# The value projection, two modulation blocks and six score steps placed inside the query/key head pipeline of an eight-core attention and retention kernel

## The chip, the cores and the metric

The program runs on the 8 cores of one Trainium2 chip. Every core executes the same instructions on its own share of the data, and no core waits for another. The metric is the device time in microseconds of the slowest core. TensorE (PE) does matrix products, VectorE (DVE) and ScalarE (ACT) do elementwise work, GpSimd (POOL) does some elementwise work and issues the weight loads, and SyncE (SP) issues the other transfers. Each engine runs its instructions in the order in which they were written, and waits on semaphores for the others.

## The reference: one step of a two-layer backbone

Layer 0 mixes tokens by grouped-query attention, layer 1 by retention; each is followed by a squared-ReLU MLP. Each sub-layer starts with an RMS norm and a shift and scale (the modulation), and ends with a gated residual. Cut to what the change touches:

```python
m = (jax.nn.silu(cond) @ w + b)[:, None, :]      # six parts: shift1, scale1, gate1, shift2, scale2, gate2
hs = modulate(rms_norm(xs, norm_g[i, 0]), ms[0], ms[1])
# attention
qkv = h @ w_qkv                                   # 8 query heads, 2 key heads, 2 value heads of 128
q = rms_norm(q, q_norm); k = rms_norm(k, k_norm)
if use_rope: q = axial_rope(q); k = axial_rope(k)
new_k.append(kp); new_v.append(vp)                # context keys and values are outputs
k_all = jnp.concatenate([cache_k, ks_], axis=1)   # 512 cached + 1024 new
v_all = jnp.concatenate([cache_v, vs], axis=1)
p = softmax(q @ k_all.T * HEAD_DIM ** -0.5); o = p @ v_all
```

A core has 1024 latent tokens of one request and 2 x 256 context tokens: 1536 columns, in three tiles of 512 (t = 0 and 1 latent, with rotary positions; t = 2 context, without).

## The kernel before: tiling, order, queues

**Layout.** Activations are kept transposed, features on the 128 partitions: xT is the fp32 residual, hT the bf16 input of a projection, 8 chunks (kc) by 3 tiles (t). One projection output of 128 x 512 is 8 matmuls over kc into one of the 8 PSUM banks (tensor ps).

**Weights** come in blocks of 128 x 4096 into four slots of wsl. prefetch() issues the next block of a fixed stream on POOL's queue whenever a slot is free; release() frees one. Until attn_hold_off() runs, the stream is held at 7 blocks (four of w_mod, three of wqkv); attn_hold_off() also issues the loads of the cached keys (ckT) and of the cached values (cv, two halves), on POOL's queue as well.

**A modulation block** (mod_blk) is 32 matmuls of 128 x 2 and a small finish on DVE that also releases the slot. With spread=True the matmuls go to the list tiny_q and are dropped in singly between larger matmuls of later steps; drain() issues what is left. There are 24 blocks: 4 at the start, 6 in attention (layer 0, blocks 4 to 9), 12 in the first MLP, 2 in the second.

**The head pipeline** (qk_items) has 30 items, 10 heads by 3 tiles, ordered by tile. An item has five stages: s0 is 8 matmuls (hT with wsl) and a square on ACT; s1 a matmul with ones (the sum of squares, ps<-sqr,onesb) and Ln and Exp on ACT (1/rms); s2 the normalisation on DVE; s3, for t < 2, the rotation matmul (ps<-arena,PTb) and a product with the cosines on POOL; s4 a product with the sines on DVE and a sum, on DVE for even heads and on POOL for odd. pipeline_steps lays step n as s0 of item n, s1 of item n-1, s2 of n-2, s3 of n-3, s4 of n-4. s0 takes PSUM banks from main_ring (0 to 3), s1 and s3 from aux_ring (4 to 7). The table NX adds work after a step: the norm of tile 1 at steps 4 to 9 and of tile 2 at steps 13 to 18 (four steps with two squares each on ACT, then the sum of squares, then 8 products on DVE and 8 scale-and-shift on ACT that write hT), and attn_hold_off at step 19. For a context key item, s2 also writes fp32 keys into P, from where SP stores them (nkT).

**Then** v_proj does all values: 12 groups of 8 matmuls of 128 x 256 (ps<-wsl,hT), copied out by ACT and DVE; the last four go through a staging area in scr, from where SP stores them (nv). After it attention_steps: 104 score steps (two matmuls of 128 x 512 into a pair of banks, one exponential of 128 x 1024 on ACT), and, 6 steps behind, parts of the product with the values (8 matmuls of 128 x 129). The exponentials write 12 buffers of P24 in turn (P_ring). P24 lies over P (buffers 0 to 3), the rotary tables (4 to 7) and scr (8 to 11), so that buffers 0 and 1 also wait for the store of the keys and buffers 8 to 11 for all users of scr.

**After it** come the output projection, the MLP of layer 0 (its modulation blocks are handed to tiny_q by the table extras0), retention, and the second MLP. The change touches nothing there but extras0.

## Time and profile before

| | |
|---|---|
| runs | 1369.76 us median of 3 (1369.71 to 1494.97) |
| the profiled execution | 1370.53 us, span of its slowest core (core 7) 1369.0 us |
| spans of the cores | 1358.6 to 1369.0 us |
| PE busy | 1238.8 us (90%) |
| DVE, ACT, POOL busy | 744.7 us (54%), 553.7 us (40%), 155.7 us (11%) |
| chain that ended last | PE 77%, DVE 7%, DMA 6%, ACT 5%, issue 4% |

Shares are averages over stages with different limits. The part that the change touches is the first 290 us: start and head pipeline to 146 us, value projection to 158 us, attention to 288 us. All times of the profile are microseconds from the first instruction of core 7.

### The profile page before, as it was taken

Reading aid. Unit: us, or ns where it says so; the run is one execution under the profiler, and the core shown is the slowest. Engines: PE = TensorE matmul, PEld = TensorE weight load, DVE = VectorE, ACT = ScalarE, POOL = GpSimd, SP = SyncE. Lnnn points to the kernel's source line nnn. Section 1 sums busy time; section 2 is a strip of 40 time slices with the busy share of each in tenths; the row PEclk is TensorE's granted clock in tenths of the full one; section 3 lists DMA queues with packets and bytes.
Section 4 is the critical chain, followed back from the end, with each engine's and each line's share of the span. In section 5 each row is a group of like instructions: output and inputs, shape, how many; then the busy total and the mean of one; then the engine's idle time right before and its main releaser. Section 6 shows DMA issues by size and latency. Waiting matters only on the chain.

```text
span 1369.0 us, 22039 instructions; the slowest of 8 cores (1358.6 to 1369.0 us)
## 1 busy us (share of the span) xinstructions
PE 1238.8 (90%) x7570; PEld 644.4 (47%) x7570; DVE 744.7 (54%) x1255; ACT 553.7 (40%) x831; POOL 155.7 (11%) x248
## 2 busy tenths in 40 slices
PE   1587789899899999997999989898999999999994
PEld 1232467654344444443455656655434444444443
DVE  3276233346466556663565646464664566655655
ACT  1487589846311221112474545453552111122132
POOL 3154000000000000000004232332000000000000
PEclk9988999999999999998999999999999999999998
DMA  9903513403451355546211222314135233232013
GB/s 180 245 10 58 112 33 74 83 1 78 112 92 32 73 97 108 94 91 105 50 32 30 79 43 66 77 33 89 36 62 106 49 62 55 39 62 48 15 62 123
DMA packets 20700, 99.18 MB, mean 72 GB/s; under 512 B 3184, under 2 KB 6256, under 8 KB 10992
## 3 DMA queue, kind: packets, MB, share of 16 engines
q0 software_dynamic: 11696, 75.01, 30.5%
q1 hardware_dynamic: 8896, 22.77, 4.8%
q8 instruction: 63, 1.03, 0.3%
q14 instruction: 45, 0.37, 0.1%
HBM read 161.24 MB, written 11.53 MB: 126 GB/s over the span
## 4 chain that ended last, share of the span: by engine, by line
PE 77%; DVE 7%; DMA 6%; ACT 5%; issue 4%; POOL 1%; DVEq 0%; ACTq 0%; SPq 0%; POOLq 0%
PE ps L296 76%; ACT arena L307 3%; DMA xT<-xin 2%; DMA wsl<-wqkv 2%; DVE arena L311 1%; ACT hT L307 1%; DVE tmr L311 1%; PE ps L299 1%; DMA nv<-arena 1%; DVE xT L320 1%; DMA wsl<-w 1%; DVE rsr L311 1%; DVE smallt L1225 1%; ACT rsr L307 0%; DVE arena L320 0%
## 5 line engine op out<-in xcount | busy, mean ns | idle before, releaser
L296 PE MATMUL ps<-hT,wsl 128*128 128x512 bf16 x2544 | 587.7, 386 | 25.2 <-ACT hT L307 13.6
L307 ACT ACTIVATE arena<-ps 128x512 f32<-128x512 f32 (+2 forms) x332 | 250.7, 768 | 502.2 <-PE ps L296 487.1
L296 PE MATMUL ps<-arena,wsl 128*128 128x512 bf16 (+1 forms) x1920 | 411.5, 369 | 6.8 <-DMA wsl<-w 5.8
L296 PEld LDWEIGHTS ps<-hT,wsl 128*128 128x128 bf16 x2544 | 249.7, 99 | 328.0 <-issue 54.0
L320 DVE SCALAR_TENSOR_TENSOR xT<-ps,modT,xT 128x512 f32<-128x512 f32 (+1 forms) x392 | 284.7, 738 | 112.8 <-PE ps L296 88.9
L296 PEld LDWEIGHTS ps<-arena,wsl 128*128 128x128 bf16 x1920 | 182.2, 98 | 198.9 <-issue 14.7
L311 DVE TENSOR_TENSOR arena<-arena 128x512 bf16<-128x512 f32 x192 | 132.7, 692 | 218.6 <-ACT arena L307 217.4
L296 PE MATMUL ps<-arena 128*128 128x129 bf16 (+2 forms) x1296 | 143.3, 257 | 19.2 <-DVE hT L326 8.2
L296 PE MATMUL ps<-scT,wsl 128*128 128x2 bf16 x768 | 100.7, 165 | 23.0 <-DMA wsl<-w_mod 18.2
L296 PEld LDWEIGHTS ps<-arena 128*128 128x128 bf16 x1296 | 93.2, 97 | 51.1 <-issue 26.9
L307 ACT ACTIVATE hT<-xT 128x512 bf16<-128x512 f32 (+1 forms) x98 | 56.5, 590 | 102.7 <-DVE xT L320 90.1
L296 PEld LDWEIGHTS ps<-scT,wsl 128*128 128x128 bf16 x768 | 60.1, 97 | 39.4 <-issue 26.7
L110 POOL DMA_DIRECT2D wsl<-w x32 | 17.0, 532 | 449.9 <-PE ps L296 449.6
L296 PE MATMUL ps<-wsl,hT 128*128 128x256 bf16 x480 | 57.8, 277 | 1.5 <-ACT arena L307 1.5
L1225 DVE BATCH_NORM_STATS2 smallt<-ps 128x6 f32<-128x256 f32 x48 | 20.7, 431 | 66.1 <-PE ps L296 63.6
L307 ACT ACTIVATE hT<-tmr,modT,gsT 128x512 bf16<-128x512 f32 x63 | 48.0, 804 | 14.7 <-DVE tmr L311 14.7
L296 PEld LDWEIGHTS ps<-wsl,hT 128*128 128x128 bf16 x480 | 47.5, 100 | 8.9 <-issue 1.8
L296 PE MATMUL ps<-hT,onesb 128*128 128x512 bf16 (+1 forms) x104 | 26.6, 392 | 23.4 <-DVE hT L311 13.4
L307 ACT ACTIVATE arena<-arena 128x512 bf16<-128x512 f32 (+2 forms) x58 | 34.6, 612 | 32.0 <-DVE arena L320 26.1
L311 DVE TENSOR_TENSOR tmr<-xT,rsr 128x512 f32<-128x512 f32 x72 | 46.2, 683 | 1.2 <-ACT hT L307 0.7
L110 POOL DMA_DIRECT2D wsl<-w_mod x24 | 12.9, 542 | 289.3 <-PE ps L296 289.3
L311 POOL TENSOR_TENSOR wsl<-arena 128x512 bf16<-128x512 bf16 x32 | 36.9, 1163 | 52.8 <-DVE arena L311 35.8
(93 smaller groups left out, 665.4 us busy)
## 6 DMA issues: line engine op xcount, KB each, us to landing
wsl<-w POOLq DMA_DIRECT2D x32, 1024.0 KB, 8.6
wsl<-w_mod POOLq DMA_DIRECT2D x24, 1024.0 KB, 9.3
wsl<-wr POOLq DMA_DIRECT2D x8, 1024.0 KB, 9.3
xT<-xin SPq DMA_DIRECT2D x3, 2048.0 KB, 19.0
yT<-xT SPq DMA_DIRECT2D x8, 512.0 KB, 2.8
wsl<-wqkv POOLq DMA_DIRECT2D x3, 1024.0 KB, 25.3
ns<-rsr SPq DMA_DIRECT2D x11, 256.0 KB, 2.2
wsl<-wo POOLq DMA_DIRECT2D x2, 1024.0 KB, 8.9
```

Of the source, the lines that this page charges most:

```text
L110: ins = e.eng.dma_start(out=out, in_=in_)
L296: return S.op("pe", lambda: nc.tensor.matmul(out, lhsT, rhs, start=start, stop=stop), r, w, inc)
L299: return S.op("pe", lambda: nc.tensor.transpose(out, in_, ident), r, w, inc)
L307: return S.op("act", lambda: nc.scalar.activation(out=out, in_=in_, func=func, **kw), r, w)
L311: return S.op(eng, lambda: e.tensor_tensor(out=out, in0=in0, in1=in1, op=op), r, w)
L320: return S.op("dve", lambda: nc.vector.scalar_tensor_tensor(out=out, in0=in0, scalar=scalar, in1=in1, op0=op0, op1=op1), r, w)
L1225: S.op("dve", lambda o_=o_, ih=ih: nc.vector.bn_stats(sm[:, 6 * ih:6 * ih + 6], o_), [b_ps[bk]], [b_small[su]])
```

## The change

The 12 value groups leave the place behind the pipeline and go after steps 9, 10, 11, 12, 14, 15, 16, 18, 20, 21, 22 and 23 of it; their copies are all on DVE, but for the second copy of the last four, which stays on ACT. Their staging moves from scr to maskt. The first two norm steps of tile 1 stay empty, and its squares go by 3, 3 and 2 after steps 6, 7 and 8. attn_hold_off moves from step 19 to step 8, and the two loads of cached values write separate buffers of the dependency tracker, so that the second no longer waits for the first. Modulation blocks 4 and 5 of layer 0 start after steps 12 and 21. s4 stands ahead of s3 in a step. aux_ring has three banks (4 to 6), since bank 7 is the modulation's. After step 23 main_ring becomes banks 4 to 6 and aux_ring bank 7, and after steps 26 to 31 one score step each is issued, on banks 0 to 3. P_ring begins at buffer 4. The slots of wqkv are released after steps 24, 28 and 30. Attention then has modulation blocks 6 to 11, and the first MLP 10 blocks instead of 12.

```diff
@@ -602,9 +602,9 @@
         A["b_scr"] = [S.dma_buf(f"scr{i}") for i in range(4)]
         A["b_ntm"] = [Buf(f"ntm{i}") for i in range(2)]
         A["b_ckb"] = S.dma_buf("ckb")
-        A["b_cvb"] = S.dma_buf("cvb")
-        A["P_ring"] = Ring(range(12)); A["qn_ring"] = Ring(range(4)); A["t1_ring"] = Ring([(tmr[:, 0, :], b_tm[0]), (tmr[:, 1, :], b_tm[1]), (A["t1c"], Buf("t1c"))])
-        A["main_ring"] = Ring([0, 1, 2, 3]); A["aux_ring"] = Ring([4, 5, 6, 7])
+        A["b_cvb"] = S.dma_buf("cvb"); A["b_cvc"] = S.dma_buf("cvc"); A["b_V0"] = Buf("V0")
+        A["P_ring"] = Ring(list(range(4, 12)) + list(range(4))); A["qn_ring"] = Ring(range(4)); A["t1_ring"] = Ring([(tmr[:, 0, :], b_tm[0]), (tmr[:, 1, :], b_tm[1]), (A["t1c"], Buf("t1c"))])
+        A["main_ring"] = Ring([0, 1, 2, 3]); A["aux_ring"] = Ring([4, 5, 6])
         A["ntm_ring"] = Ring([(A["scr"][:, i * 512:(i + 1) * 512], A["b_ntm"][i]) for i in range(2)]
                              + [(maskt[:].rearrange("p a n -> p (a n)")[:, i * 512:(i + 1) * 512], b_early[i]) for i in range(3)])
         A["t2_ring"] = Ring([(tmr[:, 2, :], [b_tm[2]]), (A["P"][:, 4 * 512:6 * 512].bitcast(F32), [A["b_P"][4], A["b_P"][5]])])
@@ -621,8 +621,8 @@
     def attn_cache():
         S.dma("pool", A["kT"][:, :, 0:512], d_ckT[:, :, :], writes=[A["b_kT"][0][0], A["b_kT"][1][0]], chan=A["b_ckb"])
         for hh in range(2):
-            S.dma("pool", A["V"][:, 0:4, hh, 0:128], d_cv[:, hh * 128:(hh + 1) * 128].rearrange("(c p) n -> p c n", p=128), writes=[A["b_V"][0]],
-                  chan=A["b_cvb"])
+            S.dma("pool", A["V"][:, 0:4, hh, 0:128], d_cv[:, hh * 128:(hh + 1) * 128].rearrange("(c p) n -> p c n", p=128),
+                  writes=[A["b_V"][0] if hh else A["b_V0"]], chan=A["b_cvb"] if hh else A["b_cvc"])
 
     def qk_items(blk, heads, is_k):
         items = []
@@ -640,6 +640,8 @@
                     for kc in range(8):
                         mm(ps[:, bk, :], sv[:, kc, oc * 128:(oc + 1) * 128], hT[:, kc, sl], kc == 0, kc == 7,
                            [blk.buf, b_hT[kc][t]], [b_ps[bk]], inc=(kc == 7))
+                        if tiny_q and kc < 7:
+                            tiny_q.pop(0)()
                     u = sq_ring.next()
                     st["sq"] = u
                     act(sqr[:, u, :], ps[:, bk, :], AF.Square, [b_ps[bk]], [b_sq[u]])
@@ -697,23 +699,26 @@
                 items.append([s0, s1, s2, s3, s4, t])
         return items
 
-    def v_proj(blk):
-        ensure(blk)
-        sv = v8(wsl[:, blk.slot, :])
-        nvst = A["scr"][:, 1024:2048].rearrange("p (j c) -> p j c", j=4)
-        for tc in range(12):
+    def v_group(blk, tc):
+        def f():
+            ensure(blk)
+            sv = v8(wsl[:, blk.slot, :])
+            nvst = maskt[:].rearrange("p a n -> p (a n)")[:, 0:1024].rearrange("p (j c) -> p j c", j=4)
             t = tc // 4
-            bk = bank_ring.next()
+            bk = A["aux_ring"].next()
             for kc in range(8):
                 mm(ps[:, bk, 0:256], hT[:, kc, tc * 128:(tc + 1) * 128], sv[:, kc, 256:512], kc == 0, kc == 7,
                    [blk.buf, b_hT[kc][t]], [b_ps[bk]], inc=(kc == 7))
+                if tiny_q and kc < 7:
+                    tiny_q.pop(0)()
             if tc < 8:
-                evac(A["V"][:, 4 + tc, :, 0:128], ps[:, bk, 0:256].rearrange("p (h n) -> p h n", h=2), [b_ps[bk]], [A["b_V"][1 + t]])
-            else:
-                cp("dve", nvst[:, tc - 8, :], ps[:, bk, 0:256], [b_ps[bk]], [A["b_scr"][2], A["b_scr"][3]])
-                cp("act", A["V"][:, 4 + tc, :, 0:128], nvst[:, tc - 8, :].rearrange("p (h n) -> p h n", h=2), [A["b_scr"][2], A["b_scr"][3]], [A["b_V"][3]])
-        if True:
-            S.dma("sp", o_nv.rearrange("(j p) c -> p j c", p=128), nvst, reads=[A["b_scr"][2], A["b_scr"][3]], chan=A["b_scr"][2])
+                cp("dve", A["V"][:, 4 + tc, :, 0:128], ps[:, bk, 0:256].rearrange("p (h n) -> p h n", h=2), [b_ps[bk]], [A["b_V"][1 + t]])
+                return
+            cp("dve", nvst[:, tc - 8, :], ps[:, bk, 0:256], [b_ps[bk]], [b_early[0], b_early[1]])
+            cp("act", A["V"][:, 4 + tc, :, 0:128], nvst[:, tc - 8, :].rearrange("p (h n) -> p h n", h=2), [b_early[0], b_early[1]], [A["b_V"][3]])
+            if tc == 11:
+                S.dma("sp", o_nv.rearrange("(j p) c -> p j c", p=128), nvst, reads=[b_early[0], b_early[1]], chan=A["b_scr"][2])
+        return f
 
     def attention_steps():
         long_ = [dict(h=h, t=t, q0=t * 512, qn=512, kcs=list(range(12))) for t in range(2) for h in range(8)]
@@ -794,7 +799,7 @@
                     kc = it["kcs"][i]
                     p0 = u * 1024 + (i % 2) * 512 + qc * 128
                     mm(ps[:, ob, o0:o0 + 129], A["P24"][:, p0:p0 + 128], A["V"][:, kc, kvh, 0:129], i == 0, i == nk_ - 1,
-                       [vbuf(kc), A["b_V1"], A["b_P24"][2 * u + i % 2]], [b_ps[ob]], inc=(i == nk_ - 1 or x == hi - 1))
+                       [vbuf(kc), A["b_V0"], A["b_V1"], A["b_P24"][2 * u + i % 2]], [b_ps[ob]], inc=(i == nk_ - 1 or x == hi - 1))
                     if tiny_q and x % 4 == 3:
                         tiny_q.pop(0)()
                     if i == nk_ - 1 and qc % 2 == 1:
@@ -1417,18 +1422,39 @@
         for i in range(4):
             NX[b_ + i] = [n0_sq(t, (2 * i, 2 * i + 1), ("act",))]
         NX[b_ + 4] = [n0_stat(t)]
+        if t == 1:
+            NX[b_] = []
+            NX[b_ + 1] = []
+            NX[b_ + 2] = [n0_sq(t, (0, 1, 2), ("act",))]
+            NX[b_ + 3] = [n0_sq(t, (3, 4, 5), ("act",))]
+            NX[b_ + 4] = [n0_sq(t, (6, 7), ("act",)), n0_stat(t)]
         NX[b_ + 5] = [n0_xr(t, (0, 1, 2), ("dve",)), n0_md(t, (0, 1, 2), True), n0_xr(t, (3, 4, 5), ("dve",)), n0_md(t, (3, 4, 5), True),
                       n0_xr(t, (6, 7), ("dve",)), n0_md(t, (6, 7), True)]
-    NX[19] = [attn_hold_off]
-    for s_, cur in enumerate(pipeline_steps([it[:5] for it in qitems], [0, 1, 2, 3, 4])):
+    def rebank():
+        A["main_ring"].items = [4, 5, 6]
+        A["aux_ring"].items = [7]
+        drain()
+    att, att_last = attention_steps()
+    exq = [mod_blk(0, hb, spread=True) for hb in range(4, 4 + 2)]
+    NX.setdefault(8, []).append(attn_hold_off)
+    for i, s_ in enumerate((9, 10, 11, 12, 14, 15, 16, 18, 20, 21, 22, 23)):
+        NX.setdefault(s_, []).append(v_group(bkv, i))
+    for i, e_ in enumerate(exq):
+        NX.setdefault((12, 21)[i], []).extend([drain, e_])
+    NX.setdefault(23, []).append(rebank)
+    NX.setdefault(24, []).append(lambda: release(bq0))
+    NX.setdefault(25, []).extend(att[0:2])
+    NX.setdefault(28, []).append(lambda: release(bq1))
+    NX.setdefault(30, []).append(lambda: release(bkv))
+    for i in range(6):
+        NX.setdefault(26 + i, []).append(att[2 + i])
+    for s_, cur in enumerate(pipeline_steps([(it[0], it[1], it[2], it[4], it[3]) for it in qitems], [0, 1, 2, 4, 3])):
         steps.extend(cur)
         if s_ in NX:
             steps.extend(NX[s_])
-    steps.append(lambda: v_proj(bkv))
-    steps.append(lambda: (release(bq0), release(bq1), release(bkv)))
     marks['qkv_done'] = len(steps)
-    att, att_last = attention_steps()
-    ex0 = [mod_blk(0, hb, spread=True) for hb in range(4, 10)]
+    att = att[8:]
+    ex0 = [mod_blk(0, hb, spread=True) for hb in range(6, 12)] + [mod_blk(1, hb, spread=True) for hb in range(0)]
     stride = max(1, len(att) // 8)
     for i, f in enumerate(att):
         steps.append(f)
@@ -1461,7 +1487,13 @@
     steps.append(mlp_alloc)
     rp = setup_ret_pieces()
     ret_layout()
-    extras0 = [[(0, 10)], [(0, 11)]] + [[(1, 2 * i), (1, 2 * i + 1), rp[i]] for i in range(5)] + [[lambda: ret_rcs()]]
+    rest = [(1, hb) for hb in range(0, 10)]
+    extras0 = [[rest.pop(0)], [rest.pop(0)]]
+    for i in range(5):
+        k_ = len(rest) // (5 - i)
+        extras0.append(rest[:k_] + [rp[i]])
+        del rest[:k_]
+    extras0.append([lambda: ret_rcs()])
     out, tail10 = mlp_steps(0, extras0, tail01, [tile_norm(1, 0, t) for t in range(3)])
     steps.extend(out)
     marks['l0_done'] = len(steps)
```

On PE, in the steps of tile 1 (behind the sum of squares of the norm, ps<-hT,onesb), before:

```order
L296 MATMUL ps<-hT,onesb 128x512 x8
L296 MATMUL ps<-hT,wsl 128x512 x8
L296 MATMUL ps<-sqr,onesb 128x512
L296 MATMUL ps<-arena,PTb 128x512
L296 MATMUL ps<-hT,wsl 128x512 x8
L296 MATMUL ps<-sqr,onesb 128x512
L296 MATMUL ps<-arena,PTb 128x512
```

and now (ps<-wsl,hT is a value group, ps<-scT,wsl a matmul of a modulation block):

```order
L296 MATMUL ps<-hT,wsl 128x512 x8
L296 MATMUL ps<-sqr,onesb 128x512
L296 MATMUL ps<-arena,PTb 128x512
L296 MATMUL ps<-wsl,hT 128x256 x8
L296 MATMUL ps<-hT,wsl 128x512 x8
L296 MATMUL ps<-sqr,onesb 128x512
L296 MATMUL ps<-arena,PTb 128x512
L296 MATMUL ps<-wsl,hT 128x256 x8
L296 MATMUL ps<-hT,wsl 128x512
L296 MATMUL ps<-scT,wsl 128x2
L296 MATMUL ps<-hT,wsl 128x512
L296 MATMUL ps<-scT,wsl 128x2
```

Each of these steps has a value group more, and behind step 12 a modulation matmul stands between two matmuls of the larger groups. On PE at the end of the pipeline, now (ps<-arena 128x512 x2 is a score step, 128x129 x8 a part of the product with the values):

```order
L296 MATMUL ps<-arena 128x512 x2
L296 MATMUL ps<-hT,wsl 128x512 x8
L296 MATMUL ps<-sqr,onesb 128x512
L296 MATMUL ps<-arena 128x512 x2
L296 MATMUL ps<-hT,wsl 128x512 x8
L296 MATMUL ps<-sqr,onesb 128x512
L296 MATMUL ps<-arena 128x512 x2
L296 MATMUL ps<-hT,wsl 128x512 x8
L296 MATMUL ps<-sqr,onesb 128x512
L296 MATMUL ps<-arena 128x512 x2
L296 MATMUL ps<-sqr,onesb 128x512
L296 MATMUL ps<-arena 128x512 x6
L296 MATMUL ps<-arena 128x129 x8
```

Four score steps stand between the last projections, two more and the seventh behind them; before, a row of 96 value matmuls and 14 score matmuls stood between the last ones matmul and the first product with the values. On ACT, the exponentials with their waits, before:

```order
L307 ACTIVATE arena<-ps 128x1024 [waits sem_pe,dsem_scr0]
L307 ACTIVATE arena<-ps 128x1024 [waits sem_pe,dsem_scr1]
L307 ACTIVATE arena<-ps 128x1024 [waits sem_pe,sem_pool]
L307 ACTIVATE arena<-ps 128x1024 [waits sem_pe]
L307 ACTIVATE arena<-ps 128x1024 [waits sem_pe,dsem_atabc,dsem_atab]
L307 ACTIVATE arena<-ps 128x1024 [waits sem_pe] x3
L307 ACTIVATE arena<-ps 128x1024 [waits sem_pe,sem_act,dsem_scr2]
L307 ACTIVATE arena<-ps 128x1024 [waits sem_pe] x3
```

and now:

```order
L307 ACTIVATE arena<-ps 128x1024 [waits sem_pe]
L307 ACTIVATE arena<-ps,epsb 128x512 [waits sem_pe,sem_dve]
L307 ACTIVATE arena<-arena 128x512 [waits sem_act]
L307 ACTIVATE arena<-arena 128x512 [waits sem_dve]
L307 ACTIVATE arena<-ps 128x1024 [waits sem_pe]
L307 ACTIVATE arena<-arena 128x512 [waits sem_dve]
L307 ACTIVATE arena<-ps 128x1024 [waits sem_pe] x3
L307 ACTIVATE arena<-ps 128x1024 [waits sem_pe,sem_act,dsem_scr0]
L307 ACTIVATE arena<-ps 128x1024 [waits sem_pe,sem_act,dsem_scr1]
L307 ACTIVATE arena<-ps 128x1024 [waits sem_pe,sem_pool]
L307 ACTIVATE arena<-ps 128x1024 [waits sem_pe] x6
```

The wait for the store of the values (dsem_scr2), which the ninth exponential had, is gone; the waits for the stores of the keys (dsem_scr0, dsem_scr1) have moved from the first two exponentials to the ninth and tenth.

## Rows read from the trace of the kernel before

**Rows 1.** The page, part 1: busy us, share of the span, instructions.
```profile
PE 1238.8 (90%) x7570; PEld 644.4 (47%) x7570; DVE 744.7 (54%) x1255; ACT 553.7 (40%) x831; POOL 155.7 (11%) x248
```

**Rows 2.** The chain of waits, 0 to 200 us: start, length, what.
```profile
146.25 9.70 PE ps L296 x72
...
159.76 12.45 DMA nv<-arena
```

**Rows 3.** Busy time by stretch: length, PE, PEld, DVE, ACT, POOL, clock, DMA share, GB/s.
```profile
173.50:182.00 8.50, 8.50 (x72) 5.80 (x73) 1.77 (x6) 6.60 (x8) 0.00 (x0) 0.75 0.00 0
```

**Rows 4.** Timeline of one step of tile 1: start, length, engine, what, [idle before].
```profile
92.37 0.38 PE L296 MATMUL ps<-sqr,onesb 128*128 128x512 bf16 x1
...
92.47 0.75 DVE L320 SCALAR_TENSOR_TENSOR arena<-ps,cst_sb,arena 128x512 bf16<-128x512 f32 x1 [1.74 <-ACT arena L307]
...
92.63 0.60 ACT L307 ACTIVATE sqr<-ps 128x512 bf16<-128x512 f32 x1 [0.26 <-PE ps L296]
...
93.13 0.68 ACT L307 ACTIVATE arena<-ps,epsb 128x512 f32<-128x512 f32 x1
93.14 0.68 DVE L311 TENSOR_TENSOR tmr<-ps,arena 128x512 f32<-128x512 f32 x1
...
93.90 0.63 ACT L307 ACTIVATE arena<-arena 128x512 f32<-128x512 f32 x1
...
94.53 0.38 PE L296 MATMUL ps<-sqr,onesb 128*128 128x512 bf16 x1
```

**Rows 5.** Timeline of the norm of tile 1: first square, PE behind it, first scale-and-shift, last projection matmuls.
```profile
65.32 1.15 ACT L307 ACTIVATE hT<-xT 128x512 bf16<-128x512 f32 x2 [5.20 <-DMA xT<-xin]
...
67.10 0.59 PE L296 MATMUL ps<-sqr,onesb 128*128 128x512 bf16 x1 [4.65 <-ACT sqr L307]
...
79.75 0.80 ACT L307 ACTIVATE hT<-arena,modT,gsT 128x512 bf16<-128x512 f32 x1
...
83.19 4.11 PE L296 MATMUL ps<-hT,wsl 128*128 128x512 bf16 x6 [1.19 <-ACT hT L307]
```

**Rows 6.** Timeline, norm of tile 2: its scale-and-shift on ACT.
```profile
111.51 1.52 ACT L307 ACTIVATE hT<-maskt,modT,gsT 128x512 bf16<-128x512 f32 x2 [0.45 <-DVE maskt L311]
```

**Rows 7.** Timeline around the cached values' loads and the PE stop behind them.
```profile
123.75 0.74 POOL L110 DMA_DIRECT2D arena<-cv  x1 [3.97 <-DMA arena<-cv]
...
125.48 1.89 PE L296 MATMUL ps<-hT,wsl 128*128 128x512 bf16 x8
...
127.51 2.71 DVE L311 TENSOR_TENSOR arena<-tmr 128x512 bf16<-128x512 f32 x1 [2.96 <-POOL tmr L311]
...
131.03 3.57 PE L296 MATMUL ps<-hT,wsl 128*128 128x512 bf16 x8 [3.45 <-DVE arena L320]
...
134.82 2.88 PE L296 MATMUL ps<-hT,wsl 128*128 128x512 bf16 x8
```

**Rows 8.** Timeline: value projection, first exponentials, the stop, matmuls behind it.
```profile
146.25 12.31 PE L296 MATMUL ps<-wsl,hT 128*128 128x256 bf16 x96 [1.50 <-ACT arena L307]
...
160.16 7.66 ACT L307 ACTIVATE arena<-ps 128x1024 bf16<-128x1024 f32 x8
...
172.29 1.94 ACT L307 ACTIVATE arena<-ps 128x1024 bf16<-128x1024 f32 x2 [4.48 <-DMA nv<-arena]
...
174.48 4.43 PE L296 MATMUL ps<-arena 128*128 128x129 bf16 x30
...
178.85 2.99 PE L296 MATMUL ps<-arena 128*128 128x129 bf16 x30
```

**Rows 9.** Instructions of the stores' tiles: time to landing of nkT, then of nv.
```profile
DMA to landing us min/median/max: 3.2/3.5/3.9
...
DMA to landing us min/median/max: 12.4/12.4/12.4
```

**Rows 10.** Timeline of the first MLP with modulation matmuls between the others.
```profile
374.88 0.38 PE L296 MATMUL ps<-hT,wsl 128*128 128x512 bf16 x1
...
375.13 0.38 PE L296 MATMUL ps<-hT,wsl 128*128 128x512 bf16 x1
```

## The prediction

> **What bounds the kernel now.** I read the page first: PE is busy for 90% of the span [rows 1], so a change pays where it takes PE idle time away or takes PE work off the path, and time moved between two stages in which PE is the limit is worth nothing. The chain of waits then says where PE is not the limit inside the first 290 us: the store of the values stands in it with 12.45 us, directly behind the value projection's matmuls [rows 2]. The timelines give three more places. ACT waits 5.20 us for the input of tile 1, and PE 4.65 us behind it [rows 5]. POOL waits 3.97 us at the second load of cached values, so a sum on DVE waits 2.96 us for POOL, and PE stops for 3.45 us [rows 7]. At the start of attention ACT does its first eight exponentials while PE mostly waits for it, then both stop, ACT for 4.48 us, until the value store has landed [rows 8]. After a stop PE is slow for a while: in 173.5 to 182 us the granted clock is 0.75 in the mean, part of it at the level of 1.2 GHz instead of 2.4 [rows 3].
>
> **The change part by part.** I compare one event, the end of the fifth exponential, since the first product with the values follows the seventh score step, and that one waits for it. Before it lies at 160.16 + 5 x 7.66/8 = 164.95 [rows 8]. A matmul of 512 columns costs 0.2155 us (2.16 us from one ones-matmul to the next, with ten in a step) [rows 4]; a value matmul 12.31/96 = 0.128, a value group so 1.03 [rows 8]; a modulation matmul between two larger ones 0.25 - 0.2155 = 0.03, a block of 32 so 0.9 to 1.0 [rows 10]. ACT needs 1.9 us for an item (0.60, 0.68, 0.63 and gaps) [rows 4] and 0.96 for an exponential [rows 8].
>
> *a. Start to the end of item 10's matmuls (before 83.19 + 4.11 = 87.30) [rows 5].* Two items more are done before ACT stops for tile 1. If that counted in full it would give 2 x 1.9 = 3.8 us. But the last two squares now stand directly ahead of the sum of squares and of item 9's matmuls. Before, an ACT item lay in parallel with these; now ACT waits while PE, just out of a long idle time, does some 10 matmuls at the low level, 4.3 us (3.57/8 = 0.43 to 0.45 for one behind the stop of [rows 7]). I take 0; bounds -3.8 and +1. Value group 0 lies in the time in which PE waits for the first scale-and-shift at 79.75 [rows 5]: nothing.
>
> *b. To the first scale-and-shift of tile 2 (before 111.51 - 87.30 = 24.2 us) [rows 5, 6].* Now PE is the limit: 5.1 us to the ones matmul at 92.37 (two steps, partly at the low level) [rows 4], five steps of 2.16 = 10.8, then 18 matmuls = 3.9, six value groups 6.2, one block 0.9, and ACT's item 1.9: 28.8. So **+4.6**. Before, the squares made ACT the limit of four of these steps, and that hides only some 2 us of the added 7.1. Bounds: +0 if PE's work hid wholly, +7.1 if none. The scale-and-shift itself is ACT's on both sides and hides value group 7.
>
> *c. To the end of item 24's matmuls (before 125.48 + 1.89 = 127.37) [rows 7].* Four value groups and the second block: 4.1 + 0.9 = **+5.0**, since PE has no gap there.
>
> *d. Items 25 and 26 (before to 134.82 + 2.88 = 137.70, so 10.3 us) [rows 7].* The cached values are loaded at step 8 and wait for nothing, so POOL's products come in time; two steps of 2.1 = 4.2. **-6.1**: the stop and the low level behind it. POOL's four issues (0.74 us for half of the values, some 3 us in all) now stand at step 8, in the norm of tile 1, where POOL has gaps. Its next load, of block 5, waits for PE's last matmul of block 4; POOL's products queue behind it, for 1 to 2 us that the longer steps give back.
>
> *e. The tail (before 164.95 - 137.70 = 27.25 us) [rows 7, 8].* Gone are the value projection (12.31) and the filling of six score steps; ACT is the limit of what is left: four items with an exponential each, 4 x 2.86 = 11.4; then Ln and Exp, one key copy and the fifth exponential, 2.9. Sum 14.3, **-12.9**; the sixth waits for another key copy, +0.6.
>
> *f. The stop in attention.* P_ring begins at the tables, and no exponential waits for the value store: -4.48, and the low level behind it, 4.43 against 2.99 us for thirty matmuls [rows 8]: **-5.9**. Late next are the key stores, which the ninth and tenth exponentials wait for. By the order of ACT in e, the two keys are normalised at about the end of the fourth and of the fifth exponential, some 6.5 and 5 us before the ninth and the tenth can start; the stores landed in 3.2 to 3.9 us [rows 9]. Hidden, with 1 to 2 us to spare.
>
> *g. First MLP.* Two blocks less of 0.9 to 1.0, where PE is the limit: **-1.9**. Attention keeps six.
>
> *h. The rings.* With three auxiliary banks and three uses in a step, the rotation matmul now waits for the sine product on DVE of the same step (0.68, behind the normalisation); and after step 23 a projection has three banks. The trace has no such wait. From below it costs nothing (3.2 us of PE in a step against 1.9 + 0.75 + 0.68 and gaps, 3.6 us, since the step before it ended, so nearly covered); from above see the slow rival. I take 0.15 us in nine steps and 1 us at the change of banks: **+2.5**.
>
> Sum: 4.6 + 5.0 - 6.1 - 12.9 + 0.6 - 5.9 - 1.9 + 2.5 = -14.1. The profiled execution took 1370.5, 0.7 more than the median, so 1369.8 - 14.1 = **1355.7 us**, said as 1355.5.
>
> **The clock, row against rule.** PE is half idle in the ACT-bound score steps, in pieces below 2 us; the slow stretches that the trace shows stand behind stops of 3.4 to 4.7 us [rows 5, 7, 8]. I therefore take 2.4 GHz in e. The Trainium skill ("TensorE: Matmul & The Clock Gate", "A second HAM failure mode: psum-queue depth-cycling") says that micro-idles between groups of matmuls that cycle through PSUM banks can make the clock fall and rise again; by that, e would come out slower, and this is the third rival.
>
> **The rivals.** *The wait moves to the key stores.* Against it: 3.2 to 3.9 us to landing. For it: the value store took 12.4 [rows 9], and the key stores now run among loads of two modulation blocks. If the second takes 12.4, the tenth exponential waits 7 us, with 1.4 of low clock behind: 1355.5 + 8.4 = 1364. The Trainium skill ("DMA: Bandwidth & Descriptors", "Queues, rings and completion order") says that each engine alternates between queues by packet, so a store of many small rows is held up by a load of large ones; it agrees with 12.4 against 3.5 and puts the keys nearer to 3.5.
>
> *PE has room after all.* a gives its 3.8, half of b's and c's added PE work hides (-4.8), h costs nothing (-2.5): 1344.4. For it: ACT alone would need far less than PE between 65 and 150 us. Against it: steps without a gap [rows 4].
>
> *The low clock holds in the tail.* Eleven matmuls of 0.43 make 4.7 us a step against 2.86: 4 x 1.85 = 7.4, and some 2 at the start of attention: 1365.
>
> *The steps close on themselves (slower than before).* Place: the auxiliary ring in the nine steps that have a rotation and a value group. If ACT runs late by an item, the rotation matmul waits for ACT's 1.9, the normalisation 0.75, the sine product 0.68, and only then come the value group 1.03 and the next projection 1.72: with gaps 6.3 us a step instead of 3.2, 9 x 3.1 = 28, less the 1.4 already counted: 1382. It decides the sign from (14.1 + 1.4)/9 = 1.7 us a step. For it: the added copies of the values on DVE, and the squares on ACT in three of the steps. Against it: ACT has 1.3 us to spare in most of these steps.
>
> **Chances.** Forecast 0.58, with its own range 1349 to 1362; key stores 0.12; room 0.14; low clock 0.08; closed steps 0.08. The range 1344 to 1366 leaves out the closed steps and the edges of the rest. 2% (27 us, about what a measurement of this kernel can tell from no change) is below 1342.4 or above 1397.2: faster 0.08, all from the room case with some of f's gain larger; within 0.89; slower 0.03.
>
> **What would show it.** No DMA of nv in the chain, and an unbroken row of exponentials from the ninth on (f). POOL without a wait between its two loads of cached values, and PE without a stop near item 25 (d). The fifth exponential's end near 156 us instead of 165 (a to e); steps of 3.2 to 3.4 us with a value group (b, c, h); squares 2.9 us apart in the last four steps (e). The prediction is wrong if a rotation matmul waits over 1 us for DVE in each step, if ACT waits for nkT, or if the low clock shows where PE only idles in pieces.

## The result: half of the forecast gain

| | before | after |
|---|---|---|
| median of runs | 1370.39 us (9) | 1363.87 us (9) |
| ratio after/before | | 0.9955, 95% interval 0.9941 to 0.9969 |
| profiled execution | 1370.5 us | 1361.8 us |
| spans of the cores | 1358.6 to 1369.0 | 1353.6 to 1360.2 |

The forecast was 1355.5 us (-14.1), a gain of less than 2%. The change gains, by 0.45%, some 6.5 us. 1363.9 lies inside the wide range of 1344 to 1366, but outside the forecast's own range of 1349 to 1362, and it is the time that the rival "the wait moves to the key stores" gave. Where executions were disturbed by a lower clock on one die they are left out of the ratios, which is why a ratio and a plain median can differ below.

The rows of after are of core 1, the slowest in that execution. First the page, part 1, to set beside [rows 1]: busy us, share of the span, instructions.

```profile
PE 1233.4 (91%) x7570; PEld 643.4 (47%) x7570; DVE 740.3 (54%) x1259; ACT 552.9 (41%) x827; POOL 154.9 (11%) x248
```

The same work is done; what changed is where engines stand still. Now the chain of waits of after, 0 to 200 us (start, length, what), which answers [rows 2]:

```profile
115.14 1.28 DVE maskt L311 x2
116.42 1.20 DVE arena L311 x2
...
121.77 11.48 PE ps L296 x53
...
157.96 13.01 DMA nkT<-arena
171.05 1.03 ACT arena L307
172.22 3.81 PE ps L296 x22
```

The value projection and the value store are out of the chain. In their place stand a DMA again, 13.01 us of it, now the second key store, and ahead of it a stretch on VectorE (115 to 121) that the chain of before did not turn on. ScalarE's timeline shows where the DMA bites (start, length, what, [idle before <- releaser]); it answers [rows 8]:

```profile
149.33 1.00 ACT L307 ACTIVATE arena<-ps 128x1024 bf16<-128x1024 f32 x1
...
152.03 1.01 ACT L307 ACTIVATE arena<-ps 128x1024 bf16<-128x1024 f32 x1
...
154.73 1.01 ACT L307 ACTIVATE arena<-ps 128x1024 bf16<-128x1024 f32 x1
...
157.46 1.00 ACT L307 ACTIVATE arena<-ps 128x1024 bf16<-128x1024 f32 x1
158.36 0.62 ACT L307 ACTIVATE arena<-arena 128x512 bf16<-128x512 f32 x1
158.88 1.93 ACT L307 ACTIVATE arena<-ps 128x1024 bf16<-128x1024 f32 x2
161.43 1.02 ACT L307 ACTIVATE arena<-ps 128x1024 bf16<-128x1024 f32 x1 [0.63 <-PE ps L296]
168.81 1.02 ACT L307 ACTIVATE arena<-ps 128x1024 bf16<-128x1024 f32 x1 [6.36 <-DMA nkT<-arena]
171.05 1.94 ACT L307 ACTIVATE arena<-ps 128x1024 bf16<-128x1024 f32 x2 [1.21 <-PE ps L296]
```

Exponentials two to five come 2.70 us apart (the prediction's step e had 2.86), the eighth ends at 162.45, and the ninth starts at 168.81: it writes over the tile from which the first key is stored. The DMA issues of 128 to 175 us (what, KB each, median us to landing), to [rows 9]:

```profile
wsl<-w_mod POOLq DMA_DIRECT2D x4, 1024.0 KB, 16.7
nv<-maskt SPq DMA_DIRECT2D x1, 512.0 KB, 21.1
nkT<-arena SPq DMA_DIRECT2D x2, 256.0 KB, 12.9
```

3.2 to 3.9 us became 12.9. GpSimd's timeline says what runs beside the stores, which are issued at 155.75 and 158.0:

```profile
72.00 1.53 POOL L110 DMA_DIRECT2D arena<-cv  x2
...
138.53 1.13 POOL L110 DMA_DIRECT2D wsl<-w_mod  x2 [0.57 <-PE ps L296]
147.97 0.53 POOL L110 DMA_DIRECT2D wsl<-w_mod  x1 [8.32 <-PE ps L296]
152.85 0.53 POOL L110 DMA_DIRECT2D wsl<-w_mod  x1 [4.35 <-PE ps L296]
```

The cached values no longer wait, as step d has it [rows 7]. But four weight loads of 1 MB are now issued between 138 and 153 us, two of them when steps 28 and 30 of the pipeline free their slots. The first two land at 149.67 and 156.48. Those of steps 28 and 30 run beside the key stores, as the prediction's rival had it: they land at 164.04 and 170.62, the key stores at 168.45 and 170.97. The value store, issued at 138.64, is under way until 159.78. Busy time by stretch (length, PE, PEld, DVE, ACT, POOL, granted clock, DMA share, GB/s), to [rows 3]:

```profile
146.00:158.00 12.00, 8.36 (x37) 3.19 (x35) 3.75 (x5) 11.51 (x18) 1.06 (x2) 1.00 1.01 170
...
158.00:169.00 11.00, 5.12 (x40) 3.39 (x40) 0.60 (x2) 4.02 (x6) 0.00 (x0) 0.82 1.01 184
169.00:175.00 6.00, 4.87 (x27) 3.01 (x28) 0.89 (x3) 3.80 (x4) 0.00 (x0) 0.50 0.10 34
```

The DMA engines are full from 146 to 169. Between 146 and 158 ScalarE is the limit (11.51 of 12 us) and TensorE's clock is granted in full, 2.4 GHz; behind the stop it stands at 0.50, that is 1.2 GHz. The 0.82 between them hides a fall of its own: from 158.15 to 161.56, ahead of the stop for the keys, the clock is at 0.50 too. TensorE of after around that place, then the same forty matmuls in the kernel before, where the clock was full:

```profile
155.88 0.59 PE L296 MATMUL ps<-arena 128*128 128x512 bf16 x2 [0.83 <-ACT arena L307]
158.61 5.12 PE L296 MATMUL ps<-arena 128*128 128x512 bf16 x40 [2.14 <-ACT arena L307]
```

```profile
165.18 3.82 PE L296 MATMUL ps<-arena 128*128 128x512 bf16 x40 [0.46 <-ACT arena L307]
```

On all eight cores of after the clock falls so at 155.0 to 159.9 us, on seven of them within the last microsecond before the fifth exponential ends, and TensorE's longest pause up to there is 2.14 us.

### Stage by stage

Mean over the eight cores of each trace, in us: the square of item 10, the first scale-and-shift of tile 2, the squares of items 24 and 26, the end of the fifth exponential, the start of the ninth, the end of the last exponential of the attention, and the end. Each cell is the length of the stage.

| stage | before | after | measured | forecast |
|---|---|---|---|---|
| start to square of item 10 (a) | 88.3 | 85.9 | -2.4 | 0 |
| to tile 2's scale-and-shift (b) | 24.4 | 30.4 | +6.0 | +4.6 |
| to square of item 24 (c) | 16.1 | 23.3 | +7.2 | +5.0 |
| to square of item 26 (d) | 10.5 | 3.9 | -6.6 | -6.1 |
| to end of fifth exponential (e) | 27.1 | 13.9 | -13.2 | -12.9 |
| rings (h), within b and c | | | | +2.5 |
| to start of ninth (f) | 5.9 | 9.9 | +4.0 | } -5.9 and |
| to end of last exponential (f) | 107.6 | 108.4 | +0.7 | } +0.6 |
| to the end (g) | 1084.0 | 1081.0 | -3.0 | -1.9 |
| sum | 1364.0 | 1356.7 | -7.3 | -14.1 |

Up to the fifth exponential the change did somewhat better than forecast, -9.0 against -6.9. It then gives 4.7 back where the forecast had another 5.3 to gain. (The sums are of unrounded stages.)

### The profile page after: what moved, and what is told of

Its sections match the earlier page's. It is cut to its first block, busy times and chain, and to the rows that moved or that the text cites. A ratio compares the mean times of both kernels' runs of the same rounds, so it can differ in the third digit from the quotient of the medians.

```text
span 1360.2 us, 21977 instructions; the slowest of 8 cores (1353.6 to 1360.2 us)
## 1 busy us (share of the span) xinstructions
PE 1233.4 (91%) x7570; PEld 643.4 (47%) x7570; DVE 740.3 (54%) x1259; ACT 552.9 (41%) x827; POOL 154.9 (11%) x248
## 4 chain that ended last, share of the span: by engine, by line
PE 77%; DVE 7%; DMA 6%; ACT 4%; issue 4%; POOL 0%; DVEq 0%; ACTq 0%; SPq 0%; POOLq 0%
PE ps L296 76%; DMA xT<-xin 2%; ACT arena L307 2%; DMA wsl<-wqkv 2%; DVE arena L311 1%; DVE tmr L311 1%; PE ps L299 1%; ACT hT L307 1%; DMA nkT<-arena 1%; DVE rsr L311 1%; DVE xT L320 1%; DMA wsl<-w 1%; ACT rsr L307 1%; DVE arena L320 1%; DVE smallt L1230 0%
## 5 line engine op out<-in xcount | busy, mean ns | idle before, releaser
L307 ACT ACTIVATE arena<-ps 128x512 f32<-128x512 f32 (+1 forms) x328 | 249.6, 773 | 496.8 <-PE ps L296 480.6
L307 ACT ACTIVATE arena<-arena 128x512 bf16<-128x512 f32 (+1 forms) x54 | 33.0, 628 | 27.0 <-DVE arena L320 25.0
```

The lines of the kernel that those rows point to most:

```text
L307: return S.op("act", lambda: nc.scalar.activation(out=out, in_=in_, func=func, **kw), r, w)
```

## The experiments

Two theories of the key wait stood first: the tile (K: whoever reuses the tile of the stored keys waits, whatever makes the store slow), and within it what makes it slow, the weight loads beside it (L) or the value store ahead of it in the same queue (Q). Then came the head: what the overshoot in b and c and the gain in a are, and what the large parts of the change are worth. In the table the numbers are means over the cores; ratios are against runs of the kernel before on the same chip. A mean wait of 0.7 or less at the ninth exponential is one for TensorE; the longer ones are for a store.

Two measures of scatter belong to it. The kernels after, e1, e2, e3 and e5 have the same work and order up to the fifth exponential, but for the keys' tile, and end it at 157.0 to 158.5: differences of some 1.5 us in that column are not read as effects. And e9 to e12 ran on a chip on which the kernel before took 1376.9 us; e15 and e16, the kernels of e9 and e12 once more on a chip with 1369.6, came out 0.5% lower in the ratio. The ratios of e6 and e15 rest on two executions each, that of e5 on three.

| run | end of 5th exp. | wait at 9th | end of last exp. | ratio (95%) |
|---|---|---|---|---|
| before | 166.4 | 2.9 | 280.0 | 1 |
| after | 157.4 | 5.9 | 275.7 | 0.9955 (0.9941-0.9969) |
| e1 keys staged elsewhere | 158.3 | 0 | 267.9 | 0.9875 (0.9808-0.9942) |
| e2 slots released later | 158.4 | 6.1 | 276.8 | 0.9909 (0.9867-0.9951) |
| e3 value store last | 158.5 | 5.1 | 275.0 | 0.9933 (0.9896-0.9970) |
| e4 before + staging | 165.9 | 0 | 275.2 | 0.9960 (0.9911-1.0008) |
| e5 loads held | 157.0 | 0.6 | 267.4 | 0.9888 (0.9868-0.9907) |
| e6 e4 + cached values | 161.4 | 0 | 271.2 | 0.9919 (0.9894-0.9944) |
| e7 e1, no blocks in head | 156.7 | 0.6 | 267.5 | 0.9926 (0.9900-0.9953) |
| e8 e1, squares back | 161.8 | 0.4 | 272.3 | 0.9936 (0.9913-0.9960) |
| e9 e6 + squares gathered | 157.1 | 0.1 | 267.5 | 0.9935 (0.9904-0.9966) |
| e15 the same again | 157.7 | 0 | 267.0 | 0.9883 (0.9864-0.9903) |
| e10 e1, norm of tile 2 split | 156.6 | 0.3 | 266.8 | 0.9909 (0.9880-0.9938) |
| e11 e1, stage order back | 159.7 | 0.7 | 270.1 | 0.9925 (0.9900-0.9951) |
| e12 e7, four banks | 153.8 | 0.3 | 264.5 | 0.9931 (0.9905-0.9957) |
| e16 the same again | 153.5 | 0.4 | 264.3 | 0.9887 (0.9871-0.9904) |
| e13 e12 + split | 155.5 | 0.7 | 266.6 | 0.9896 (0.9882-0.9910) |
| e14 e9 + split | 160.8 | 0 | 269.8 | 0.9916 (0.9899-0.9932) |

### e1: the keys staged in another tile

```
-  kn32 = A["P"][:, hd * 1024:(hd + 1) * 1024].bitcast(F32)
-  ub = [bP[2 * hd], bP[2 * hd + 1]]
+  kn32 = rsr[:, 1 + hd, :]
+  ub = [b_rs[1 + hd]]
```

> The changed kernel, with the fp32 context keys staged in rsr (rows 1 and 2, free by then) instead of under the exponentials' buffers 0 and 1, so that no exponential waits for the stores of the keys. Theory K (what failed is step f: the stop moved from the value store to the key stores): the ninth exponential follows the eighth on every core, where it waits 4.9 to 6.4 us now, the low clock behind it goes too, and the time falls by 6 to 8 us, to 1356 to 1358. Rival S (PE and ACT are level in attention and the stop costs nothing of its own, the missing gain lies in the pipeline): no wait at the ninth exponential, but the end of attention where it was, 1362 to 1364.

1355.94 us. No exponential waits, though the stores are as slow as in after (core 1):

```profile
wsl<-w_mod POOLq DMA_DIRECT2D x4, 1024.0 KB, 14.4
nv<-maskt SPq DMA_DIRECT2D x1, 512.0 KB, 18.1
nkT<-rsr SPq DMA_DIRECT2D x2, 256.0 KB, 12.2
```

From the fifth exponential to the last it takes 109.6 us against 118.3 in after: the key wait costs 8.7, of which 5.9 is the wait itself and the rest what comes behind it. Theory K holds: rival S had no gain from it.

### e2: slots released later in the program (a miss)

```
-  NX.setdefault(28, []).append(lambda: release(bq1))
-  NX.setdefault(30, []).append(lambda: release(bkv))
+  if i == 40:
+      steps.append(lambda: (release(bq1), release(bkv)))
```

> The changed kernel, with the slots of the second and third wqkv block released some ten score steps into attention instead of after steps 28 and 30, so that modulation blocks 8 and 9 are not loaded while the keys are stored. Theory L (the key stores are slow since loads run beside them): they land in 3 to 5 us instead of 11 to 13, no wait at the ninth exponential, 1356 to 1358. Theory Q (they are slow since they stand behind the value store on SP's queue, which itself takes 21 us): with two loads fewer the value store is done sooner, but the keys still take 6 to 9 us and the ninth exponential waits 1 to 3 us; 1360.

(The edit put them behind the 41st score step of the attention part, not the tenth.) 1363.28 us, the wait 6.1, and the two loads issued at 145.84 and 150.73 on core 0, where after has 146.40 and 151.28. GpSimd had nothing else in its queue, so it reached the moved instructions at once and waited only for the last reader of each slot. On an engine with nothing else to do the place in the program made no difference; the run tells nothing of L.

### e3: the value store behind the key stores

```
-  if tc == 11:
-      S.dma("sp", o_nv..., nvst, ...)
+  NX[31].append(nv_store)
```

> The changed kernel, with the store of the values issued behind the two stores of the keys instead of some 17 us ahead of them. Theory Q: the keys land in 3 to 5 us, no wait, 1356 to 1358. Theory L: the loads of blocks 8 and 9 are still beside them, so they land in 9 us or more, the wait stays at 3 us or more, 1361 to 1363.

1363.55 us; the key stores land in 9.2 to 12.0 us over the cores (after: 10.9 to 13.5) with nothing ahead of them in their queue, and the stretch from the fifth exponential to the last is 116.4 us against 118.3. Q is worth at most some 2 us.

### e5: the loads really held

```
+  def held_release():
+      S.wait_tokens("pool", [("pe", S.engs["pe"].count)])
+      release(bq1)
+      release(bkv)
...
+  if i == 10:
+      steps.append(held_release)
```

> The changed kernel, with one wait added: GpSimd, which issues the weight loads, waits at the eleventh score step after the head pipeline for TensorE to have reached that place, and only then frees the slots of the second query block and of the value block and issues the loads (1 MB each) that go into them. So two of the four w_mod loads that are under way between 138 and 170 us no longer run beside the key stores. Theory L (the key stores land late because the loads share the rings with them): the stores land in 4 to 7 us as in the kernel before instead of 11 to 13, the ninth exponential waits under 1.5 us instead of 5.9 (mean of the cores), and the time falls by 4 to 6 us on the changed kernel, to 1358 or 1360. Theory Q (order in the store's own queue, of which the run with the value store issued later showed at most 2 us): the stores still land in over 10 us, the wait stays at 5 to 6 and the time at 1363 to 1364. Should the first two loads alone (issued at 137) be enough to hold the stores back, it comes out half way: landing 8 to 10 us, wait 3, time 1361.

1355.2 us, with the keys in their old tile. GpSimd and SP on core 1, and then the landing of the key stores:

```profile
137.02 1.13 POOL L110 DMA_DIRECT2D wsl<-w_mod  x2 [0.57 <-PE ps L296]
161.60 1.07 POOL L110 DMA_DIRECT2D wsl<-w_mod  x2 [23.45 <-PE ps L296]
```

```profile
154.24 2.54 SPq L110 DMA_DIRECT2D nkT<-arena  x2
```

```profile
nkT<-arena SPq DMA_DIRECT2D x2, 256.0 KB, 2.0
```

Two loads that start 9 to 14 us later make the same store land in 2.0 instead of 12.9 us, on all eight cores in 2.0 or 2.1. L is shown, and it beats the expectation's 4 to 7: on this core the first two loads, and the value store with them (153.84), had landed before the keys' stores were issued, so that these ran alone. From the fifth exponential to the last it takes 110.4 us, 7.9 less than in after. That rule of the Trainium skill ("DMA: Bandwidth & Descriptors", "Queues, rings and completion order") which has an engine take its queues in turn, packet by packet, agrees with this: the trace counts 288 packets for the two key stores and 576 for four loads of four times the size each, so store and load have 144 packets alike, and by taking turns a store would get along about as fast as the load's packets do. That is a reading of the rule; no run changed the packets. The prediction quoted the rule and then judged the keys to be "nearer to 3.5".

### e4 and e6: the small parts of the change alone

e4, in the kernel before:

```
-  nvst = A["scr"][:, 1024:2048]...
+  nvst = maskt[:]...[:, 0:1024]...
```

> The kernel before, with one part of the change alone: the values are staged in maskt instead of scr, so that no exponential waits for their store. By step f this is worth 4.5 us of waiting and 1.4 of low clock on the cores that set the time (four of the eight wait only 0.6 us now): 1364 to 1365, and the cores that waited end level with the others. Rival S: within 1 us of the kernel before.

1366.15 us, somewhat more than expected, and a ratio whose interval includes 1; but no exponential waits, and from the fifth exponential to the last it takes 109.3 us against 113.6. This is what there was to gain in f: 4.2 in the mean of the cores, since only some of them waited for the value store (4.5 to 4.9 us on four, 2.6 on one, 0.7 or less on three). Those four were also the slowest cores, 1366.5 to 1369.0 us against 1358.6 to 1361.8, so for the time of the slowest core the wait counted in full: in e4 the slowest profiled core took 1362.7. The key stores land in 3.7 us (median on core 1; 3.2 to 5.6 over the cores).

e6 adds `attn_hold_off` at step 8 and the chain between the two halves of the cached values taken out:

> The kernel before, with the two small parts of the change alone: the value staging in the mask tile, and the cached values held off from step 8 instead of 19 with the chain between their two DMAs taken out. No value group, score step or modulation block is moved. Theory of the prediction (its step d, 10.3 us that hang on the cached values at items 25 and 26, and its step f, the wait at the ninth exponential, are each paid once and add): the run with the staging alone gave 1366; this one loses up to 6 more, to 1360, and the ninth exponential still waits for nothing. Rival: the square of item 26 comes earlier but the ten or so items behind it are bound by TensorE and by ScalarE as before, so that the end of the fifth exponential moves by less than 2 us: 1364 to 1366. If the first holds, the twelve value groups, six score steps and two blocks in the pipeline are worth nothing or less.

The square of item 26 comes 5.4 us earlier than in e4 and the fifth exponential 4.5. What step d frees, the rest of the head takes up only in small part, so the expectation's first theory holds and its rival (under 2 us) does not; the ratio falls to 0.9919.

### e7 and e8: what is in the head

e7 (`exq = []`, six blocks in attention, twelve in the MLP), with the keys staged as in e1:

> The changed kernel with the keys staged in the other tile (the run of 1356), and with no modulation block in the head pipeline: the six blocks of attention are 4 to 9 as in the kernel before, and the MLP part has twelve again. Theory B (the two blocks are the overshoot of steps b and c: 0.9 to 1.0 us of matmuls each, and as much again in evacuations that the tiny matmuls and the banks wait for): the stretch from item 10 to the first scale-and-shift of tile 2 falls from 30.9 to 28 or 29, the next to item 24 from 23.6 to 21 or 22, the fifth exponential ends 3.5 to 4.5 earlier, the MLP part takes back 1.9, and the time is 1353 to 1355. Rival (the overshoot is in the value groups, their banks and TensorE's waits for the rotation on VectorE): the head shortens by the blocks' matmuls alone, 1.9, the MLP takes 1.9 back, and the time stays at 1356.

Theory B missed: the fifth exponential comes 1.6 earlier, not 3.5 to 4.5, hardly more than the scatter, and the two stretches b and c together take 53.2 us where the five kernels with blocks take 53.6 to 54.5. The blocks are not the overshoot. The part behind the last exponential is 2.1 us longer (1083.5 against 1081.4), as step g has it.

e8 (the squares of tile 1 two at a time at steps 4 to 7 as before, instead of 3, 3 and 2 at steps 6 to 8):

> The changed kernel with the keys staged in the other tile (the run of 1356), and with the squares of tile 1 spread as in the kernel before, instead of gathered two steps later. It tests the one stage where the prediction put no change and the measurement shows a gain: the square of item 10 comes at 86.0 instead of 88.3. If the gathering is the cause, item 10 goes back to 88 or later, and if nothing behind it takes that up, the fifth exponential ends 2 us later and the time is 1358. Rival (the item comes earlier because the last two stages of the pipeline change places, or because the first value groups fill PE): item 10 stays at 86, the time at 1356.

This is where stage a's gain is from, and it is larger than a's 2.4: item 10 at 90.9 instead of 86.0 (85.6 to 86.6 in the five kernels named above), the fifth exponential at 161.8 instead of 158.3. ScalarE's timeline and TensorE's first matmul behind it in e8 (core 0), then in after (core 1), to [rows 5]:

```profile
66.88 1.15 ACT L307 ACTIVATE hT<-xT 128x512 bf16<-128x512 f32 x2 [6.83 <-DMA xT<-xin]
67.94 0.58 ACT L307 ACTIVATE sqr<-ps 128x512 bf16<-128x512 f32 x1
...
68.77 0.58 PE L296 MATMUL ps<-sqr,onesb 128*128 128x512 bf16 x1 [5.97 <-ACT sqr L307]
```

```profile
62.62 0.60 ACT L307 ACTIVATE sqr<-ps 128x512 bf16<-128x512 f32 x1 [0.47 <-PE ps L296]
63.11 0.68 ACT L307 ACTIVATE arena<-ps,epsb 128x512 f32<-128x512 f32 x1
63.89 0.63 ACT L307 ACTIVATE arena<-arena 128x512 f32<-128x512 f32 x1
66.60 1.67 ACT L307 ACTIVATE hT<-xT 128x512 bf16<-128x512 f32 x3 [2.08 <-DMA xT<-xin]
...
69.00 0.38 PE L296 MATMUL ps<-sqr,onesb 128*128 128x512 bf16 x1 [2.15 <-ACT sqr L307]
```

x tile 1 lands near 66.8 either way. Where its squares are queued first, ScalarE stands 6.83 us in front of them with an item's square behind it, and TensorE waits 5.97 for that. Where they come two steps later, ScalarE evacuates two more items meanwhile and waits 2.08, and TensorE 2.15.

### e9, e15: the small parts with the squares gathered

The kernel before with staging, cached values and gathered squares; no value group, score step or block moved.

> The kernel before with three small parts of the change (value staging in the mask tile; cached values from step 8 and unchained; the squares of tile 1 gathered in steps 6 to 8) and without its large ones: no value group, score step or modulation block is moved. The run with the first two had the end of the fifth exponential at 161.4 (mean of the cores) and its undisturbed executions at 1357 to 1360; taking the gathering out of the changed kernel cost 3.5 us there and at the end. Theory G (the gathering is worth the same 3.5 to 4 us in either kernel, since ScalarE waits for the DMA of x tile 1 with items queued behind it in both): item 10 at 85.5 instead of 89.3, fifth exponential at 157.5 to 158, time 1355 to 1356, as much as the whole change with its keys staged elsewhere (1356), so that the large parts bring nothing. Rival (in the kernel before, TensorE is less full and takes the gain up in its other waits): fifth exponential at 160 or later, time 1358 to 1360, and the large parts bring 3 us.

> The kernel of e9 again (the kernel before with value staging, cached values and gathered squares; no value group, score step or block moved). By the events of e9's first die: fifth exponential at 157, last exponential at 267.5, spans of 1353 to 1354 and a time of 1355 to 1356, 1% below the kernel before. If the large parts are worth their own 3 us after all, it is 1358 or more, as e14 was (1357.9) with its fifth exponential at 160.8.

Fifth exponential at 157.1 and 157.7, last at 267.5 and 267.0, ratios 0.9935 and 0.9883. ScalarE of e15, core 1, at the first exponentials:

```profile
151.23 3.83 ACT L307 ACTIVATE arena<-ps 128x1024 bf16<-128x1024 f32 x4
155.45 1.94 ACT L307 ACTIVATE arena<-ps 128x1024 bf16<-128x1024 f32 x2 [0.38 <-PE ps L296]
157.72 13.64 ACT L307 ACTIVATE arena<-ps 128x1024 bf16<-128x1024 f32 x14 [0.34 <-PE ps L296]
```

The first exponential comes some 5 us later than in after, and then there is nothing between them: no item, no store. By the events of the traces three small edits reach what the whole change reaches with its key wait repaired (last exponential at 267.9 in e1, 267.4 in e5), and in e15's ratio too (e1 0.9875, e5 0.9888); that of e9 is higher by 0.5%, on the other chip.

### e10 to e14, e16: the overshoot of b and c

VectorE at 113 to 122 us of after, core 1, and TensorE's wait behind it:

```profile
115.14 1.28 DVE L311 TENSOR_TENSOR maskt<-xT,rsr 128x512 f32<-128x512 f32 x2
116.34 1.28 DVE L311 TENSOR_TENSOR arena<-xT,rsr 128x512 f32<-128x512 f32 x2
117.55 1.88 DVE L311 TENSOR_TENSOR maskt<-xT,rsr 128x512 f32<-128x512 f32 x3
119.35 0.68 DVE L311 TENSOR_TENSOR arena<-xT,rsr 128x512 f32<-128x512 f32 x1
...
120.95 0.67 DVE L311 TENSOR_TENSOR arena<-ps,arena 128x512 f32<-128x512 f32 x1
```

```profile
121.77 0.58 PE L296 MATMUL ps<-arena,PTb 128*128 128x512 bf16 x1 [3.53 <-DVE arena L311]
122.14 3.62 PE L296 MATMUL ps<-hT,wsl 128*128 128x512 bf16 x8
```

With three auxiliary banks the rotation matmul needs the bank that VectorE's sine product still reads, and that product stands behind eight products of the norm. After the stop eight matmuls take 3.62 us instead of 1.89. The prediction took c for "PE has no gap there"; here is the gap. e10 spreads the norm over steps 17 to 19, and moves the seventh value group from step 16 to 17:

```
-  for t, b_ in ((1, 4), (2, 13)):
+  for t, b_ in ((1, 4), (2, 12)):
...
+  if t == 2:
+      one = NX[b_ + 5]
+      NX[b_ + 5] = one[0:2]; NX[b_ + 6] = one[2:4]; NX[b_ + 7] = one[4:6]
```

> The changed kernel with the keys staged in the other tile (the run of 1356), and with the norm of tile 2 one step earlier and its eight products and eight scale-and-shifts spread over steps 17, 18 and 19 instead of all in 18 (the seventh value group moves from step 16 to 17, for the bank). There, TensorE waits 3.5 us for VectorE, whose queue has the eight products ahead of the item. Theory D (these 3.5 us, and with them the overshoot of step c, are the price of one pile on VectorE and ScalarE): the wait of 3.5 goes to under 1, the fifth exponential ends 2 to 4 us earlier than 158.3, the time is 1352 to 1354. Rival (ScalarE is the bound from item 16 on, and only the place of the wait changes): the fifth exponential ends at 157.5 to 158.5 and the time stays at 1355 to 1356.

Waits of TensorE, 60 to 145 us, core 0 (total, times, longest), first e1, then e10:

```profile
PE ps L296 <- DVE tmr L311: 4.8, 5, 1.8
PE ps L296 <- DVE arena L311: 3.5, 1, 3.5
```

```profile
PE ps L296 <- DVE tmr L311: 5.9, 5, 2.8
...
PE ps L296 <- DVE arena L311: 1.4, 2, 1.0
```

The wait shrinks by 2.1 and its neighbour grows by 1.1; the fifth exponential comes 1.7 earlier than in e1 and 0.4 earlier than in e5, so that a gain of the split is not shown. e11 puts the last two stages back in their old order (`pipeline_steps([it[:5] ...], [0, 1, 2, 3, 4])`):

> The changed kernel with the keys staged in the other tile (the run of 1356), and with the last two stages of an item in the order of the kernel before: the rotation matmul of one item ahead of the sine product of the item before it. With three auxiliary banks the two then share a bank and step h of the prediction (0.15 us a step and 1 us at the change of banks) is put to the test from its other side. Theory: TensorE's waits for the sine product (VectorE tmr, 4.8 us in 5 waits) fall by 2 or 3 us, since the rotation matmul no longer stands behind it; but banks are used one step longer, and with a value group between them a bank would be taken again while it is still read, so the wait comes back at the value group: no net difference, 1355 to 1357. Rival: the rotation's wait was real and is removed, fifth exponential 2 us earlier, 1354.

1.4 us later than e1, where no difference was expected, but 1.3 of that stands already at item 10 (87.3 against 86.0), and b and c together take what they take in e1 (54.7 and 54.5): whether the swap gains anything is not shown. e12 gives the fourth bank back (`Ring([4, 5, 6, 7])`), which can be had only without blocks in the head:

> The run without modulation blocks in the head (e7), and with the fourth auxiliary bank, which the blocks had taken, given back to the ring. It measures step h (rings: +2.5). Theory of the prediction: the waits for VectorE's sine product (5.1 us in 6 waits on core 0) go, the stretches b and c are 1.5 us shorter in sum (nine steps at 0.15), the fifth exponential ends at 155.2 instead of 156.7, time 1354. Rival (the waits are for the product itself and not for its bank): nothing moves, fifth exponential at 156.5, time 1355.5 to 1356.

> The kernel of e12 again (keys staged elsewhere, no block in the head, four auxiliary banks). By the events of e12's first die: fifth exponential at 153.5, last exponential at 264, spans near 1347 and a time of 1349 to 1351, 1.4% below the kernel before. If the four microseconds are given back behind the head, as in e13 (fifth exponential 155.5, last 266.6, time 1355.1), it is 1353 to 1355.

153.8 and 153.5 against 156.7 in e7, and b and c together 49.9 and 50.0 against 53.2: the bank costs some 3 us (step h: 2.5), twice what e12's expectation had (1.5). In the list of TensorE's waits (core 1, 60 to 145 us) the 3.6 us for the sine product's tile tmr are gone, and the 3.5 for the one in the arena have become 2.2; waits for ScalarE's scale-and-shift have grown from 3.2 to 7.3:

```profile
PE ps L296 <- ACT hT L307: 7.3, 14, 1.9
PE ps L296 <- DVE arena L311: 2.2, 2, 1.4
```

The time, 0.9887, is no better than e5's, and e16's expected 1349 to 1351 us became 1355, as its rival had it. The last exponential ends 3 us earlier than in e5, but behind it stand the two modulation blocks again: with twelve blocks in the first MLP that part takes 1082.2 to 1084.5 us (before, e4, e7, e13, e14, e15, cores 0 to 3 of e12, cores 4 to 7 of e16), with ten 1079.8 to 1081.6 (after, e1, e2, e3, e5, e8), some 2.8 more in the mean.

> The changed kernel with the keys staged in the other tile, no modulation block in the head, four auxiliary banks (the run e12, fifth exponential at 153.8, mean of the cores) and the norm of tile 2 spread over steps 17 to 19 (as in e10). Theory A (the bank and the pile on VectorE are two prices and add): fifth exponential at 152 to 152.5, last exponential at 263, spans of an undisturbed die 1345.5, some 18 us or 1.3% below the kernel before. Rival (with four banks the wait for VectorE is down to 2.2 us and spreading it gives nothing): 153.5 to 154, spans 1347.

> The kernel before with the small parts of the change (value staging, cached values, squares of tile 1 gathered) and the norm of tile 2 spread over steps 17 to 19. No value group, score step or block is moved. Theory A (the pile on VectorE and ScalarE costs 1.7 us in either kernel): the fifth exponential ends at 155 to 155.5 instead of 157.0, and the large parts at their best (e13) are worth 3 us. Rival (here, where TensorE has no value groups, spreading gives nothing, since the wait is for ScalarE): 157, and the large parts at their best are worth 4 to 5 us.

Both missed: with the split the fifth exponential ends 1.9 us later than with four banks alone, and 3.5 later than e9 and e15 (mean 157.3). Spreading the norm hurts where four banks are there. In e13 TensorE now stands 2.93 us before a value group, for VectorE's sine product, where e12 had no such stop (core 1, 115.95 us); in e14 it stands twice for 2.10 us, for ScalarE, whose scale-and-shift waits for VectorE (core 1, 112 and 119 us). Neither was tried apart.

No version beats the others clearly. The ratios of 0.9883 to 0.9888 (e5, e15, e16), some 1353 to 1356 us, beat the kernel before (1370) and the change (0.9955); that of e1 (0.9875) has an interval that just touches the change's, and all four overlap. e15 is the smallest edit.

## Why the prediction was wrong

**f failed, and with it the time.** "Late next are the key stores ... Hidden, with 1 to 2 us to spare" took the landing, 3.2 to 3.9 us, from a place where one load was under way and had 2.9 us left (core 7: load landed at 149.35, stores issued at 146.45 and 147.75), and carried it into one where the same change had put two fresh loads. What was measured there is 12.9. The wait was 5.9 us at the ninth exponential and the tenth followed its own store, 8.7 us in all by e1 and 7.9 by e5. The landing that fitted stood in the same group, 12.4 us for the value store [rows 9]; the rival that used it gave 8.4 us and 1364, and had 0.12. A smaller part of f is also the sample: -5.9 was read on core 7, one of those that waited, while the mean of the cores, in which the stages are counted here, had 4.2 to gain (e4). Of the 6.8 us between forecast and measured sum, f makes 10.0 (+4.7 against -5.3), and a, the rest of the head and g give 3.2 back.

**a was mis-sized.** 0, with -3.8 as its bound, for a stage that gained 2.4, and whose edit is worth 3.5 at the fifth exponential (e8). The wait of 5.20 us for the DMA and of 4.65 behind it were among the prediction's own rows [rows 5]; the moved squares let ScalarE work through it.

**b, c and h together were nearly right**, +12.1 forecast and +13.2 measured, in part by luck: errors cancel. The price of a value group, 1.03 us, was taken from a row of which 3.4 us ran at 1.2 GHz (clock 0.50 from 147.06 to 150.48); at the full clock a group takes 0.87 (91.21 to 92.08 in after), so ten of them were priced 1.6 too high. In h, 9 x 0.15 + 1 is 2.35, not 2.5. Against that, 3.5 us of c is TensorE waiting for VectorE, not TensorE's own work, which the prediction denied, and the bank costs some 3 (e12, e16). The blocks cost 1.6 or less, where 1.9 was forecast (e7).

**d and e were right** (-6.6 and -13.2 against -6.1 and -12.9), each in its own stage. But b, c and e are one sum: value groups and blocks that leave the tail come back in the head, +13.2 against -13.2. e15, which moves none of that, ends the fifth exponential at 157.7, after at 157.4.

**g** was right in sign and somewhat small: -3.0 in the stage, 2.1 by e7, some 2.8 by the means of the kernels with ten and with twelve blocks, where 1.9 was forecast.

**The clock**: over most of e it stood at 1.00, and e took what was forecast. But the sign that the prediction named, low clock where PE only idles in pieces, did come, at the end of e and the start of f, on all eight cores: it fell to 0.50 with TensorE's pauses at 2.14 us or less, and forty matmuls took 5.12 us instead of 3.82. As ScalarE was the limit there, little of it shows: waits of 0.63 us for TensorE at the eighth exponential of after and of 0.7 or less at the ninth in e1, e5 and e7. So the rule of the Trainium skill ("TensorE: Matmul & The Clock Gate", "A second HAM failure mode: psum-queue depth-cycling"), by which short pauses between groups of matmuls can make the clock fall, is borne out at that place. The prediction's ground against it, that the slow stretches of the trace stand behind stops of 3.4 to 4.7 us, was misread: in before (core 7) two more, from 116.34 and from 147.06, stand behind pauses of 1.50 us at most.

"PE has room after all" was half right in a, and wrong in h. "Steps close on themselves" did not come.

## What to carry to other kernels

Before a landing time is carried over to a new place, list what else is in flight there and how much of it is left; a small store beside fresh 1 MB loads is not the store that was measured behind the end of one, and a tile that waits for it should not be the next to be reused. Work that is moved from a stage where it is the limit to one that is just as full gained nothing here, so price both stages in one sum; the small edits that let an in-order engine pass a late DMA (here the squares and the cached values) and a staging tile that nothing else needs gave all of it, within the scatter. Moving the release of the slots later in the program did not delay the loads, since GpSimd had nothing else to do (e2); a wait did (e5).

## What was not expected of the hardware

The same two stores of 256 KB landed in 2.0 to 2.1 us in e5, where on half of the cores nothing ran beside them, in 3.2 to 6.0 in before, with one load of 1 MB that had 1.6 to 5.4 us left, and in 10.9 to 13.5 in after, with two loads of which the second had 10 to 15 us left. The number to look at is that rest: in every trace but e5's, on every core, the second key store landed 0.2 to 2.7 us behind the last load issued before it, whatever its own size would need. The value store of 512 KB shows the same with nothing ahead of it in its own queue: in before it landed 0.8 to 2.3 us behind the load issued just ahead of it, 9.5 to 12.9 us in all; in e5 it took 16.7 to 18.5 us and in after 18.8 to 21.6, with one and then three more loads issued meanwhile. It is the loads, far more than the store's own queue, that set such times (e5, and e3 for what the queue adds).

And a stop of TensorE of 3.53 us cost another 1.7 behind it, eight matmuls in 3.62 us instead of 1.89.
